# Scaling the probabilities of a windowed attention on GpSimd in place of ScalarE

## The edit

The four scalings of each unit, multiplications of 128x384 rows by one factor per row, are issued by GpSimd. ScalarE's order is then exponentials of the next unit, copy of the transposes, and every second unit the copy of the output. The semaphores and what they count are as they were.

```diff
--- before.py
+++ after.py
@@ -603,6 +603,15 @@
                         soft(n + 2)
                 assert done[0] == len(todo)
 
+            @block.gpsimd
+            def _(pool):
+                for n in range(UNITS):
+                    pool.wait_ge(inverse, n + 1)
+                    for h in range(G):
+                        row = sm[:, n % 2, h, :]
+                        last = pool.tensor_scalar(row, row, mx[:, n % 2, 6, h:h + 1], None, ALU.mult)
+                    last.then_inc(normed, 1)
+
             @block.scalar
             def _(act):
                 def exps(n):
@@ -612,13 +621,6 @@
                         nc.scalar.activation(sm[:, b, h, :], sm[:, b, h, :], ACT.Exp, bias=mx[:, b, 2, h:h + 1], accum_out=mx[:, b, 4, h:h + 1])
                     nc.scalar.activation(mx[:, b, 5, :], mx[:, b, 3, :], ACT.Exp).then_inc(expd, 1)
 
-                def norm(n):
-                    b = n % 2
-                    act.wait_ge(inverse, n + 1)
-                    for h in range(G):
-                        last = nc.scalar.activation(sm[:, b, h, :], sm[:, b, h, :], ACT.Copy, scale=mx[:, b, 6, h:h + 1])
-                    last.then_inc(normed, 1)
-
                 def copy(n):
                     act.wait_ge(pT_done, n + 1)
                     if n >= 2:
@@ -631,7 +633,6 @@
 
                 exps(0)
                 for n in range(UNITS):
-                    norm(n)
                     if n + 1 < UNITS:
                         exps(n + 1)
                     copy(n)
```

## The computation

```python
s = jnp.einsum('bnqkgd,bnskd->bnkgqs', qb, kb).astype(jnp.float32) * (Dh ** -0.5)
s = jnp.where(mask[None, :, None, None], s, -jnp.inf)
sk = sink.astype(jnp.float32).reshape(KV, G)[None, None, :, :, None, None]
m = jnp.maximum(jnp.max(s, -1, keepdims=True), sk)
p = jnp.exp(s - m)
p = (p / (jnp.sum(p, -1, keepdims=True) + jnp.exp(sk - m))).astype(v.dtype)
o = jnp.einsum('bnkgqs,bnskd->bnqkgd', p, vb)
```

## The kernel as it stood

| | before |
|---|---|
| time, median of 3 runs (lowest to highest) | 3654.26 us (3653.07 to 3654.35) |
| span of the profiled execution | 3650.1 us |
| TensorE matmul busy | 3305.2 us (91%) |
| VectorE busy | 2544.8 us (70%) |
| ScalarE busy | 2031.4 us (56%) |
| GpSimd busy | 391.0 us (11%) |

### Profiler output for the unedited kernel

The page is one execution under the profiler, slowest core; times in us unless marked ns, Lnnn a source line. Parts: engine busy times, 40 slices in busy tenths (PEclk is TensorE's granted clock), DMA queues, the critical chain, the costliest instruction groups (busy, mean ns, idle before and its releaser), DMA issues. The chain is left out here.

```text
span 3650.1 us, 51757 instructions
## 1 busy us (share of the span) xinstructions
PE 3305.2 (91%) x18872; PEld 2770.0 (76%) x18872; DVE 2544.8 (70%) x4025; ACT 2031.4 (56%) x2823; POOL 391.0 (11%) x309
## 2 busy tenths in 40 slices
PE   8995779599999999978987899999869999999993
PEld 7883468499999999966873456658769999999992
DVE  4988945776676766747766788875666676666765
ACT  3117942266666666643437788762246666666664
POOL 0000011111111111102210000001111111111102
PEclk9998989699999999998988999999879999999996
DMA  3001223577777777753322110013277787777864
GB/s 125 32 33 42 67 78 117 168 256 251 255 241 246 259 247 248 240 166 108 108 77 76 35 41 23 23 38 125 98 258 253 234 259 247 259 246 237 258 218 158
DMA packets 361095, 588.84 MB, mean 161 GB/s; under 512 B 17680, under 2 KB 284048, under 8 KB 359440
## 3 DMA queue, kind: packets, MB, share of 16 engines
q1 hardware_dynamic: 339728, 511.75, 41.7%
q0 software_dynamic: 14336, 50.34, 6.1%
q10 hardware_dynamic: 6912, 25.17, 1.7%
HBM read 505.42 MB, written 78.64 MB: 160 GB/s over the span
## 5 line engine op out<-in xcount | busy, mean ns | idle before, releaser
L1256 PE MATMUL h_ps<-xT,high 128*128 128x384 f32 x3584 | 1068.5, 360 | 2.7 <-DVE xT L1378 2.7
L1374 DVE TENSOR_TENSOR low<-raw,high 128x2048 fp32r<-128x2048 f32 x384 | 876.8, 2284 | 155.8 <-ACT high L1318 148.4
L1257 PE MATMUL h_ps<-xT,low 128*128 128x192 f32 x3584 | 906.7, 253 | 0.0
L1318 ACT ACTIVATE high<-raw 128x2048 fp32r<-128x2048 f32 x384 | 734.3, 1913 | 283.4 <-PE yp_ps L1289 176.2
L1257 PEld LDWEIGHTS h_ps<-xT,low 128*128 128x128 f32 x3584 | 686.4, 192 | 1.3
L1256 PEld LDWEIGHTS h_ps<-xT,high 128*128 128x128 f32 x3584 | 677.0, 189 | 5.0 <-issue 3.5
L1439 DVE TENSOR_TENSOR gate_up<-h_ps,cross 128x384 f32<-128x384 f32 x256 | 142.7, 558 | 298.8 <-ACT cross L1337 298.8
L1337 ACT ACTIVATE cross<-h_ps 128x384 f32<-128x384 f32 x256 | 125.6, 491 | 264.9 <-PE h_ps L1260 264.8
L200 DVE SCALAR_TENSOR_TENSOR cat<-glu,taps,cat 128x272 f32<-128x272 f32 (+33 forms) x480 | 256.7, 603 | 0.0
L1938 DVE TENSOR_REDUCE col<-s_ps 128x1 f32<-128x1024 f32 (+1 forms) x192 | 200.4, 1044 | 62.2 <-PE s_ps L1884 61.8
L1981 ACT ACTIVATE p<-s_ps,col 128x1024 f32<-128x1024 f32 (+1 forms) x192 | 186.5, 971 | 57.8 <-DVE col L1938 57.8
(11 more groups left out here) (254 smaller groups left out, 5943.3 us busy)
## 6 DMA issues: line engine op xcount, KB each, us to landing
raw<-moe_w_gate SPq DMA_DIRECT2D x128, 1024.0 KB, 5.3
raw<-moe_w_up SPq DMA_DIRECT2D x128, 1024.0 KB, 7.7
raw<-moe_w_down SPq DMA_DIRECT2D x128, 1024.0 KB, 7.0
rows_x<-x ACTq DMA_DIRECT2D x24, 512.0 KB, 2.6
rows_acc<-ax ACTq DMA_DIRECT2D x24, 512.0 KB, 2.7
r<-rows_acc SPq DMA_DIRECT2D x24, 512.0 KB, 5.9
rows_qT_parts<-q_turned SPq DMA_DIRECT2D x12, 1024.0 KB, 4.0
q<-rows_qT_parts SPq DMA_DIRECT2D x24, 512.0 KB, 3.8
```

The source lines that it names most:

```text
L1256: nc.tensor.matmul(ps, wh[:, n, k, :], xT[:, u, place(k), :, :].rearrange("p s n -> p (s n)"), start=(k == 0), stop=False)
L1257: nc.tensor.matmul(ps[:, 0:SLOTS], wl[:, n, k, :], xT[:, u, place(k), 0, :], start=False, stop=False)
L1318: nc.scalar.activation(split_view(high, at), piece_view(at), ACT.Copy).then_inc(high_ready, 1)
L1374: nc.vector.tensor_tensor(split_view(low, at), piece_view(at), split_view(high, at).bitcast(F32), ALU.subtract).then_inc(low_ready, 1)
```

## On the chip

The kernel now needs 1.1% more time.

| | before | after |
|---|---|---|
| time, median (lowest to highest) | 3653.66 us (3652.93 to 3654.35) | 3693.37 us (3692.84 to 3699.71) |
| ratio to before, 95% interval | 1 | 1.0113 (1.0101 to 1.0126) |
| span of the profiled execution | 3650.1 us | 3691.1 us |
| VectorE busy | 2544.8 us | 2556.1 us |
| ScalarE busy | 2031.4 us | 1983.6 us |

The kernel became 39.7 us slower, all of it in the stage of the change: the first transposes of the stage start at 300.0 us before and 304.4 after, the last at 455.0 and 496.3.

A forecast was written before the change was run, and what follows sets the result against it. The prediction took VectorE to set the pace in the changed stage: held taps, 24 x 0.6 = 14 us, less some 3 us won back, gave +11 us, so 3665 us, range 3650 to 3692.

The forecast's parts named there:

- At 0.6 us, four take 2.4 us of a 6.5 us period.: GpSimd's scalings in each unit: no row priced a 384-element one, so 0.6 us each was taken beside ScalarE's 604 ns.
- keeps slack: Chain over scaling and transposes to the next scores: scores end at 369.7 us, VectorE wants them at 371.5.
- the term for waiting: VectorE's waiting for scores ahead of the masking: the chain was expected to keep slack, so the sum added nothing for it.
- a scaling well over 1 us: GpSimd's scalings so long that the chain becomes the limit: the time ends near 3700 us; no chance of its own given.
- The row of one element at 237 ns: Profile row for a GpSimd scaling of one element, cited beside ScalarE's 604 ns when a 384-element scaling had no row.
- VectorE sets the pace: In the stage from 300 to 455 us, VectorE was taken as the limit, busy 149.57 of 155 us.
- ScalarE's relief is worth little: Taking 2.12 us a unit from ScalarE returns at most VectorE's 5.4 us of idle time, and about 2 us at the start.
- The 3 us that the prediction counted as won back: Gain from relieving ScalarE, from VectorE's idle time and the stage's start, subtracted from the held taps' 14 us.
- a tap is held up once per unit: VectorE's convolution taps, reading two SBUF tensors, blocked by a GpSimd scaling once in each unit: 24 x 0.6 = 14 us.
- The masking was not held: VectorE's masking behind the taps reads PSUM and one SBUF tensor, so GpSimd should not hold it.

## Looking back

### Why the prediction was wrong

The prediction was 3665 us, with a range to 3692; measured were 3693.4 us, 39.7 us more than before.

**The main cause.** Four scalings of 128x384 take GpSimd 5.95 us a unit on average (4.9 to 6.95), and they stand in a chain: reciprocal, scalings, transposes, scores, and the masking two units on. With 5.67 us of scalings, and 1.53 us of transposes and 1.56 us of scores at TensorE's full clock, the chain is 8.8 us long, while VectorE wanted the scores 7.9 us after the reciprocal in the kernel before (a period of 6.5 us and two taps of 1.4). At TensorE's lower clock, transposes and scores take up to 2.8 and 2.9 us, and the chain is 11.4. VectorE's wait ahead of the masking grew from 3.8 to 31.9 us, and that is the larger part of the 39.7 us. With the scalings replaced by fills of about the same length that read nothing, ScalarE as free and no tap held, the kernel took 3691.5 us, at a granted clock of 0.82 in place of 0.88: a chain this long is enough for the whole loss. Shortening the chain gives most of it back: with the scalings as multiplications of two tensors, 1.05 in place of 1.50 us each, the kernel took 3672.0 us, with the scores taken out of the chain 3674.0, and with a third buffer as well 3669.4.

**The step that failed: "At 0.6 us, four take 2.4 us of a 6.5 us period."** The prediction priced a scaling on GpSimd at 0.6 us, ScalarE's duration, for want of a row. Alone on GpSimd the scaling takes 1.245 us, 2.5 ns an element and 0.28 us fixed, and 1.50 us on average beside the taps. It was mis-sized by a factor of 2.1 to 2.5. The next step, that the chain "keeps slack" because scores end at 369.7 us and are wanted at 371.5, was read rightly from the rows, but 1.8 us of slack bear scalings of 2.4 in place of 2.1 us and not of 5.7. So the term for waiting, which the sum had at nothing, measured 28.1 us. The prediction named this very case, a scaling well over 1 us and a time near 3700 us, as the far end, above its range; that case came about. The row of one element at 237 ns was a floor and nothing more, and a sum that rests on an unpriced operation should have had its range worked out at twice and at three times the guess.

**That VectorE sets the pace and ScalarE's relief is worth little: right for the kernel before, no longer for the kernel after, where VectorE itself waits 31.9 us ahead of the masking.** ScalarE's busy time fell by 48 us and nothing of it shows in the time: with the same delay in the chain the kernel took 3691.8 us with ScalarE scaling and 3691.5 us without. Where the chain was short enough, the time rose about as VectorE's busy time did: 15.5 and 15.4 us with the scores ahead and a third buffer, 3.8 and 3.9 us with two heads scaled by each engine, 10.3 and 14.0 us with GpSimd scaling a tile that nobody needs. The 3 us that the prediction counted as won back did not come: the stage's first transposes start 4.4 us later.

**That a tap is held up once per unit, 14 us in all: the mechanism right, the size near, in part by luck.** With GpSimd scaling a scratch tile for which nobody waits, the kernel lost 10.3 us; with GpSimd filling such a tile, which it does not read, it took 3655.3 us against 3654.1. But a tap was held for up to 0.40 us in the kernel after (its longest tap is 1.16 us, before it was 0.77), not for a whole scaling of 1.25 us; more collisions of a smaller size made a sum like the one forecast. The masking was not held, as forecast: 552 ns before and after. How much of the 39.7 us the held taps make in the kernel after is not settled. VectorE's busy time grew by 11.3 us, but where it waits for scores anyway a tap held earlier can cost nothing more, and the run without held taps lost almost as much, with TensorE at a lower clock.

**Which side waits, and how long.** The Trainium skill, "SBUF — State Buffer", Who interferes with whom, says that a VectorE instruction with two SBUF inputs contends with a GpSimd instruction that reads SBUF and not with one that only writes it. The traces agree: taps of 528 columns took 855 ns beside scalings of a scratch tile and 756 ns beside fills of one. The same section of the Trainium skill calls the shared ports an exclusive lock, and says, of VectorE's two-port modes, that the loser fully blocks for the whole instruction. One wide scaling with two inputs comes near this for the taps (a tap of up to 3.25 us beside an instruction of 3.18 us); the narrow scalings with one input do not (up to 0.40 us beside one of 1.25 us alone). The Trainium skill, "GPSIMD Engine Reference", Engine selection, has elementwise work with two inputs at about half of VectorE's speed on GpSimd, and work with one input at roughly line rate. Here it was the other way round between the two forms: 384 elements with one input and a factor took 1245 ns and with two inputs 992 ns, and the measurement decides.

### What to carry to other kernels

Before work moves to an engine for which the profile has no row of that form, price it with one probe, alone and beside its neighbours; another engine's duration for the same shape is no guide. Then follow the moved work around its loop to the point where the pacing engine needs its result, and compare the whole length, at TensorE's lower clock too, with the period: an engine that is nearly idle by its busy share (GpSimd, 11% before the change and 14% after) can still be the longest link. If it must run beside VectorE's two-input instructions, cut its reads into short instructions (four a unit cost 17.7 us here, one of the same work 52.7), and keep the moved work small, as the 128x4 addition that brought 4.5 us.

### What the runs showed of the hardware that was not expected

- Alone, GpSimd multiplies 128x384 by a factor per row in 1245 ns and two tensors of that size in 992 ns. 192, 768 and 1536 elements by a factor take 764, 2205 and 4161 ns.
- How GpSimd holds a VectorE instruction with two SBUF inputs depends on the form: a one-input multiplication of 384 columns lengthened a tap from at most 0.77 to at most 1.16 us, a two-input one to 1.33 us, and a two-input one of 1536 columns to 3.25 us. GpSimd lost as well: a scaling beside taps took up to 2.27 us. Fills cost the taps nothing. Why the short forms give way earlier no run separates.
- In the kernel after, TensorE waited 56 us in all for the scalings and its granted clock from 300 to 455 us was 0.88 in place of 0.95, which lengthened the chain that made it wait; six products of 128x128 ahead of each wait brought the clock back to 0.95 and 8 us with it. With fills in the place of the scalings it was 0.82, and 0.73 with ScalarE's scalings beside them. That the waiting alone brought the clock down is not shown: beside GpSimd's fills that nobody waited for it was 0.87, and with the two-input scalings, for which TensorE waited 38.6 us, 0.98.
